# Down weights of the later experts issued by ScalarE instead of SyncE in a mixture-of-experts stage

### What is the reference?

```python
def grouped_experts(xf, expert_idx, expert_w, e_gate, e_up, e_down):
    ...  # tokens sorted by expert into blocks of rows
    def run(args):
        xb, e = args
        hb = jax.nn.silu(xb @ e_gate[e]) * (xb @ e_up[e])
        return hb @ e_down[e]
    y_rows = lax.map(run, (x_rows, blk_expert)).reshape(n_rows, D)
    return jax.ops.segment_sum(y_rows * row_w[:, None], row_tok, num_segments=T + 1)[:T]
```

### Which lines change?

Down loads of experts 3 to 31 leave SyncE's list. ScalarE issues each at the end of a block's turn, after it has issued the store of the block before, on its own queue. The turn is the block before the expert's first one, or later where the slot's former expert has not finished its down product by then. The first three experts' loads stay with SyncE. The waits before a load are the same as before.

```diff
+def down_turn(e):
+    was = before_in_slot(e)
+    return max(HALVES + 1 if was is None else last_quad(was) + 1, first_quad(e) - 1)
...
                     todo.append((max(free + 0.5, first_quad(e) - LEAD), 0, load_gate_up, e))
-                    todo.append((max(free + 1.6, first_quad(e) + 1.35 - LEAD), 1, load_down, e))
...
-                    elif was is None and kind == 0:
+                    elif was is None:
                         sp.wait_ge(late_gate, HALVES)
-                    elif was is None:
-                        sp.wait_ge(late_emb, HALVES)
-                        for s in range(2):
-                            sp.wait_ge(base_stored[s], 16 * len(range(s, NT, 2)))
-                    elif kind == 0:
+                    else:
                         sp.wait_ge(gu_done, last_quad(was) + 1)
-                    else:
-                        sp.wait_ge(y_all_done, last_quad(was) + 1)
                     load(n)
...
+                def load_down(e):
+                    s, was = slot_of(e), before_in_slot(e)
+                    expert = act.value_load(turn[0:1, e:e + 1], min_val=0, max_val=NE - 1)
+                    if was is None:
+                        act.wait_ge(late_emb, HALVES)
+                        for k in range(2):
+                            act.wait_ge(base_stored[k], 16 * len(range(k, NT, 2)))
+                    else:
+                        act.wait_ge(y_all_done, last_quad(was) + 1)
+                    act.dma_start(wd[s][:, :].rearrange("p k n -> p (k n)"),
+                                  d["e_down"][ds(layer, 1), ds(expert, 1)].rearrange("l e (p k) n -> (l e p) (k n)", k=2)).then_inc(wd_in[s], 16)
+
+                act.wait_ge(turn_loaded, 16)
                 act.wait_ge(tab_loaded, 16)
...
                     if q in range(2, HALVES + 1, 2):
                         stored_base(len(EARLY) + q // 2 - 1)
+                    for e in range(FIRST_SLOTS, NE):
+                        if down_turn(e) == q:
+                            load_down(e)
                 stored_rows(QUADS - 1)
```

### Where does the old version spend its time?

The page is one execution under the profiler, slowest core; times in us unless marked ns, Lnnn a source line. Parts: engine busy times, 40 slices in busy tenths (PEclk is TensorE's granted clock), DMA queues, the critical chain, the costliest instruction groups (busy, mean ns, idle before and its releaser), DMA issues. The chain is left out here.

```text
span 2452.3 us, 39565 instructions
## 1 busy us (share of the span) xinstructions
PE 2246.9 (92%) x14448; PEld 1164.2 (47%) x14448; DVE 1160.3 (47%) x2954; ACT 729.4 (30%) x1454; POOL 335.6 (14%) x514
## 2 busy tenths in 40 slices
PE   7999987989999999999599999688889999999977
PEld 3555554557455443333255555455655544333323
DVE  3444444665686312322345554466568752222226
ACT  2555553543211011000145545444323011110012
POOL 1021006830000200000100000296000020000011
PEclk9999998998999999999799999899899999999998
DMA  9476127733510869999753421565323146899976
GB/s 342 161 261 237 59 60 191 198 71 122 193 56 5 347 238 363 406 420 420 260 186 94 129 69 51 151 191 146 122 73 147 31 188 256 343 374 421 420 299 248
DMA packets 229654, 512.00 MB, mean 209 GB/s; under 512 B 60614, under 2 KB 138382, under 8 KB 204088
## 3 DMA queue, kind: packets, MB, share of 16 engines
q1 hardware_dynamic: 182760, 385.68, 43.6%
q0 software_dynamic: 27136, 85.62, 9.8%
q10 hardware_dynamic: 19552, 38.02, 4.2%
HBM read 382.90 MB, written 126.32 MB: 208 GB/s over the span
## 5 line engine op out<-in xcount | busy, mean ns | idle before, releaser
L507 PE MATMUL pj_zp<-pj_w,pj_xT 128*128 128x512 f32 (+1 forms) x1280 | 504.5, 541 | 5.9 <-DMA pj_w<-in_w_in 5.9
L507 PEld LDWEIGHTS pj_zp<-pj_w,pj_xT 128*128 128x128 f32 x1280 | 225.5, 192 | 204.4 <-issue 193.0
L2325 PE MATMUL op_bank<-ex_wgu,h 128*32 128x512 f32 x2688 | 297.1, 594 | 3.2 <-DMA ex_wgu<-in_e_up 3.2
L2148 PE MATMUL op_bank<-op_wout,op_hT 128*128 128x512 f32 x512 | 226.9, 601 | 3.1 <-DVE h L2632 1.7
L2869 DVE TENSOR_TENSOR ex_h<-ex_sil,op_bank 128x256 f32<-128x256 f32 x42 | 17.7, 421 | 367.1 <-ACT ex_sil L2513 367.1
L2325 PEld LDWEIGHTS op_bank<-ex_wgu,h 128*32 128x32 f32 x2688 | 84.5, 110 | 190.6 <-issue 187.4
L2345 PE MATMUL op_bank<-ex_wd,ex_hT 128*32 128x512 f32 x1344 | 154.6, 601 | 8.9 <-DMA ex_wd<-in_e_down 7.4
L2148 PEld LDWEIGHTS op_bank<-op_wout,op_hT 128*128 128x128 f32 x512 | 97.4, 193 | 120.7 <-issue 118.4
L1248 ACT ACTIVATE at_p<-at_s,at_nmx 128x640 f32<-128x640 f32 (+7 forms) x128 | 94.8, 740 | 172.7 <-DVE at_nmx L1211 172.1
L2513 ACT ACTIVATE ex_sil<-op_bank 128x256 f32<-128x256 f32 x42 | 16.1, 383 | 423.7 <-PE op_bank L2325 423.7
L1159 PE MATMUL at_tp<-ident,at_p 128*128 128x128 f32 x576 | 88.3, 281 | 35.8 <-DVE at_pT L1217 25.2
(11 more groups left out here) (486 smaller groups left out, 3453.2 us busy)
## 6 DMA issues: line engine op xcount, KB each, us to landing
ex_wgu<-in_e_gate SPq DMA_DIRECT2D x64, 1024.0 KB, 11.6
ex_wgu<-in_e_up SPq DMA_DIRECT2D x64, 1024.0 KB, 15.0
ex_wd<-in_e_down SPq DMA_DIRECT2D x64, 1024.0 KB, 18.0
h<-scratch_XR SPq DMA_DIRECT2D x42, 512.0 KB, 16.9
scratch_XR<-pj_zero POOLq DMA_DIRECT2D x38, 512.0 KB, 7.8
pj_w<-in_w_in SPq DMA_DIRECT2D x8, 2048.0 KB, 17.9
pc_ckv<-in_cache_ckv SPq DMA_DIRECT2D x200, 64.0 KB, 2.0
cv_cch<-scratch_Z POOLq DMA_DIRECT2D x48, 256.0 KB, 4.3
```

Of the source, the lines that this page charges most:

```text
L507: last = pe.matmul(zp[c % ZB][:, 0:cn], xT[:, t % 2, k, :], w[:, k, c0:c0 + cn], start=(k == 0), stop=(k == KC - 1), skip_group_check=True)
L2148: last = pe.matmul(op[n][:, :], hT[:, t, c, :], wout[:, c, n * 512:(n + 1) * 512], start=(c == 0), stop=(c == KC - 1))
L2325: last = pe.matmul(gu[q % 2][part], xT[q % 2][:, c, part], wgu[s][:, :, c, :], start=(c == 0), stop=(c == KC - 1), skip_group_check=True)
```

### How fast was the old version?

| what | us |
|---|---|
| median of 3 runs | 2455.68 (2449.44 to 2460.41) |
| the profiled execution's time | 2454.07 |
| its span | 2452.3 |
| TensorE busy in the span | 2246.9 (92%) |
| ScalarE busy in the span | 729.4 (30%) |
| SyncE's queue, share of the DMA engines | 43.6% |
| median landing of a down load | 18.0 |

### Did it help?

The kernel now needs 0.63% more time.

The changed kernel took 2472.38 us (median of 6 runs, 2467.57 to 2475.81) against 2456.82 us for the kernel before in the same launches: a ratio of 1.0063 with a 95% interval of 1.0044 to 1.0083. It is slower by 15.6 us, and lies above the range of 2447 to 2465. The profiled execution has a span of 2465.9 us, 13.6 us more than before.

The account below looks back on a forecast made before the run. Transfers at 420 GB/s were taken to bound the expert blocks, about 1 us per three blocks slower than TensorE. Terms -9.1, +7 to 9 and 0 to 5 were summed as 0 to +5 us at most: 2456 us, range 2447 to 2465.

Parts of the forecast that it names:

- -9.1: Expert blocks, both layers: us saved as waits for down weights and the slower matmuls in layer 1 mostly go.
- +7 to 9: Later gate and up products: us given back in waits, as transfers lose the lead gained during down-weight pauses.
- 0 to 5: Next blocks' gate and up weights: us added by the changed order, with down loads taking half the rate.
- The transfers bound the later blocks: Each layer's 21 expert blocks: transfers at 420 GB/s are slower than TensorE by about 1 us per three blocks.
- The waits for down weights, 9.1 us, should mostly go: Down products: 3.49 us in layer 0, 3.89 plus 1.70 us in layer 1, mostly saved by leaving SyncE's list.
- A down load takes half the rate; 1 MB ahead of the gate and up weights, 2.5 us per layer: Next blocks' gate and up weights: a down load on the second queue halves their rate, costing 2.5 us per layer.
- Two queues together move 404 instead of 420 GB/s: Full transfers, 350 us: strongest way to slower, 4% lost, giving 2470 us; chance of slower overall 0.12.
- The rival that SyncE, freed from its waits, runs too far ahead: Follow-up theory, blocks 5 and 7: early gate and up weights delay down loads; old waits restore 2456 to 2460 us.

### Why was the prediction wrong?

The prediction was 2456 us, no change, from four steps. Its sum, -9.1, +7 to 9 and 0 to 5, runs from -2.1 to +4.9 us and not from 0; that is not what made it wrong.

**"The transfers bound the later blocks": held, with a shift.** In the full stretches the transfers ran at 419 to 421 GB/s, with weights in one queue or in two. When the down loads of experts 3 to 14 were issued ahead of the stores, so that the waits for down weights fell from 8.2 to 1.1 us in layer 0, the gate and up products waited 7.1 us there instead of none. What is taken from one wait turns up in another, as forecast.

**"The waits for down weights, 9.1 us, should mostly go": this step failed.** They grew to 25.6 us: 17.05 us of waiting in the down products of blocks 5 and 7 and 8.5 us of slower matmuls after it. The reasoning was that a load taken out from behind 4 MB of gate and up weights must land earlier. The prediction had no term for what the load meets in its new place. Block 5's load was issued 1.5 us after the start of block 6's gate and up product (0.4 before), behind the 0.5 MB store of finished rows. For 3.1 us after its issue the queue moved nothing, then it moved the store for 3.7 us at a third of the engines, then the load for 4.7 us at half of them. From issue to product it took 12.7 us, against 11.2 in the old list; 6.7 were left. With the loads of experts 3 to 14 ahead of the store, and nothing else changed, block 5 waited 1.07 and 2.16 us instead of 6.01 and 5.97, block 7 not at all, and the ratio to the kernel before fell from 1.0063 to 1.0025. So the main cause, the larger part of the loss, is a load that is needed soon, issued at the end of ScalarE's turn behind a store, on a queue that has to share the engines.

**"A down load takes half the rate; 1 MB ahead of the gate and up weights, 2.5 us per layer": right in size, and it is the rest of the loss.** While both queues moved weights, each moved half of the packets (106 and 109 in four us). When ScalarE had only the loads of experts 15 to 31, the kernel still took 1.0029 (1.0014 to 1.0045) of the time before. Block 19's gate and up product started 2.7 us later after block 6's than in the kernel before, with one more down load of 1.05 MB moved ahead of its weights, and its matmuls took 1.7 us more after the longer wait (8.77 instead of 7.07). One queue kept the weights in the order in which the blocks need them; two queues do not. In the changed kernel itself no gate and up product waited, since the longer pauses in blocks 5 and 7 gave the transfers a lead. With the loads of experts 15 to 31 half a block later the waits for gate and up weights were zero too, and the down products waited instead, for a ratio of 1.0109.

**"Two queues together move 404 instead of 420 GB/s" was the feared way to slower: it did not happen.** The kernel was slower by order, not by rate. That this rival's 2470 us lies near the measured 2472.38 is chance.

The rival that SyncE, freed from its waits, runs too far ahead fell: with its old waits put back and the loads left with ScalarE, the ratio was 1.0080 (1.0061 to 1.0100), and block 5 waited 6.50 us. What part of block 5's wait the sharing alone makes, without the store ahead, was not isolated; the run meant for it, with SyncE waiting for the landings, starved the transfers instead and took 1.0144.

### What carries over to other kernels?

Where transfers are full, a second queue adds no rate and gives up the one thing that a single queue has, the order of need: ask what stands ahead of the load in its new queue, what share that queue gets while the other has work, and how many us are left until the product. Put the load that is needed next ahead of the stores; here that took away the larger part of the loss, though it still left the kernel 0.25% slower than with one queue. The shorter median landing (18.0 to 12.4 us) said nothing of the time here; look up the load that the longest wait names.

### What was not expected of the hardware?

A queue's share is not one number. Beside SyncE's 8 KB packets ScalarE's queue got a third of the bytes while it moved a store in 4 KB packets (0.28 of 0.85 MB, 69 packets on each side) and half while it moved a load in 8 KB packets (0.86 of 1.70 MB). And in the changed kernel its first packet came 3.1 us after the load's issue and 4.1 us after the store's. The mean over the whole stretch, 34%, shows none of this.

The cost of a wait is more than the wait, and its length does not tell how much. After 6.01 us of waiting 32 matmuls took 6.49 us instead of 3.64, and the granted clock from 1000 to 1005 us, around the wait's end at 1001.58, was 0.55 of full, near the lower of its two levels, 1.2 GHz. After 2.20 us they took 5.34, but after 3.49 us in the kernel before they took 3.64.
